# The experts' query projection on tokens that are not yet scaled, with the scaling moved to VectorE beside it

## The chip, the cores and the metric

The kernel runs on one core of one Trainium2 chip. The metric is the device time of one execution in microseconds (us); lower is better. A core has a tensor engine (TensorE; PE in the profile, with PEld for its weight loads), a vector engine (VectorE, DVE), a scalar engine (ScalarE, ACT), GpSimd (POOL) and a sync engine whose queue starts most of the transfers (SyncE, SP). They run side by side and wait for one another with semaphores.

## The reference

One step of a hybrid encoder for 256 prompt tokens and 64 sample tokens of width 1024. Two layers follow one another, each with a mixer, a cross attention and a mixer of experts (PEER). Only the last matters here:

```python
xp = xp + peer(rmsnorm(xp, g_ffn[i]), w_peer_q[i], peer_keys[i], peer_u[i], peer_v[i])

q = (xb @ w_q).reshape(Tb, PEER_HEADS, 2, PEER_HALF)          # 8 heads, 2 halves of 128
s = jnp.einsum('thpc,hpnc->thpn', q, sub_keys)                # 128 keys a half
sv, si = lax.top_k(s, PEER_TOPK)                              # 16 of 128, twice a head
cand = sv[:, :, 0, :, None] + sv[:, :, 1, None, :]            # 256 sums
top, pos = lax.top_k(cand, PEER_TOPK)                         # 16 experts a head
gate = jax.nn.softmax(top, axis=-1)
act = jax.nn.gelu(jnp.einsum('td,thkd->thk', xb, ue))
```

Here `rmsnorm` divides each token by the root of its mean square and multiplies it by a gain row. The sample tokens go through the same code.

## The kernel before

All large products are computed in three matmuls: each operand is split into an upper part (rounded) and a lower part (the rest), and upper times upper, upper times lower and lower times upper are summed in PSUM. Weights are split on the chip in quarters of a 128-column block: ScalarE copies the upper part (line 1405), GpSimd subtracts it to give the lower part (line 721, `lower_parts`), and TensorE runs six matmuls a quarter (`split_block`, lines 829 to 831). Four quarters are held at a time, so a quarter's place comes free when TensorE has used it. Tokens are held transposed, 8 blocks of 128 features by 320 tokens, in `uT_hi` and `uT_lo`.

A layer's part around the change runs in this order. The attention's output projection `xo` (`token_major`, lines 861 to 869) adds two column halves to the tokens `x` on VectorE (`add_to_x`, lines 1633 and 1636). Then comes the norm `fn`: ScalarE sums squares and takes the root (lines 1216, 1217, behind a table load at 1222), VectorE scales each row by the reciprocal and the gain (`scale_rows`, line 1618), TensorE transposes (line 811), ScalarE copies the upper part out of PSUM (line 1230) and VectorE subtracts (line 1625). Then sixteen blocks of the query projection `pq` alternate with sixteen key products (line 1092), one block behind. VectorE searches each key product for its best sixteen (`best16`, `choose`, from line 1910), then the sums (from 1928), then builds the gate values (to 2034); ScalarE takes their exponentials between expert blocks. TensorE goes on with the expert blocks `up`; before the 34th of them it transposes the picks (line 1106), which VectorE needs for one-hot matrices (line 2039 on). The rest of the experts (`gb`, `ur`, then the values) follows.

Jobs of TensorE are numbered in the order of `STAGES`. Jobs for VectorE go round four PSUM banks (`DBANKS`), jobs for ScalarE round four others (`ABANKS`); job n waits until job n - 4 has been emptied (`d_bank`, `a_bank`). The order on each engine is the order in which the program is written. GpSimd's queue also holds the loads of the gain rows (`gain_load`); in layer 0 the one for a later norm waits there for the scaled rows, ahead of the projection's splits.

## Time and profile before

| | us |
|---|---|
| median of 3 runs | 2386.66 |
| lowest and highest | 2384.74, 2390.9 |
| the profiled execution | 2388.59 |
| its span in the trace | 2387.0 |
| TensorE busy | 2339.0 (98% of the span) |
| VectorE, ScalarE, GpSimd busy | 1471.1, 1262.9, 1442.9 |

The profile is of one execution on the chip. A page shows busy shares, a strip of the span in forty slices, the transfers, the chain of work that ended last and the costliest groups of instructions; other views show the instructions in order of time, groups by line, waits, and busy time by stretch. Times in the trace start at the span's start, and the execution's own time is 1.59 us more than the span. TensorE's ends are modelled, so a start is safer to read than a duration. The granted clock is a share of the full 2.4 GHz.

### The profile page before, as it was taken

What the parts mean: (1) busy time and instruction counts of PE and PEld (TensorE: products, weight loads), DVE (VectorE), ACT (ScalarE), POOL (GpSimd) and SP (SyncE); (2) the same over time, 40 slices, a digit from 0 to 9 for tenths busy, and PEclk for the clock granted to TensorE, in tenths of its full rate; (3) what the DMA queues carried; (4) which work ended last, traced back from release to release, by engine and by line L of the source; (5) the groups of instructions that cost most, each with busy time, mean ns of one, the idle gap of its engine ahead of it and who ended that gap; (6) DMA issues with size and microseconds to landing.
All of it is one profiled execution on the core that took longest, in us unless ns stands there. A gap on an engine that the chain in (4) does not pass through costs nothing.

```text
span 2387.0 us, 42926 instructions
## 1 busy us (share of the span) xinstructions
PE 2339.0 (98%) x13862; PEld 2093.0 (88%) x13862; DVE 1471.1 (62%) x3037; ACT 1262.9 (53%) x2864; POOL 1442.9 (60%) x1819
## 2 busy tenths in 40 slices
...
GB/s 221 121 106 75 208 141 124 89 166 151 256 274 285 259 274 246 322 346 335 349 327 295 142 141 115 83 155 151 253 288 268 269 272 247 315 349 322 358 337 157
DMA packets 219901, 548.72 MB, mean 230 GB/s; under 512 B 49601, under 2 KB 135617, under 8 KB 194446
## 3 DMA queue, kind: packets, MB, share of 16 engines
...
## 4 chain that ended last, share of the span: by engine, by line
PE 73%; POOL 15%; issue 8%; DVE 1%; ACT 1%; POOLq 1%; DMA 0%; SPq 0%; ACTq 0%; DVEq 0%
PE psum L1070 29%; POOL w_split L721 14%; PE psum L829 9%; PE psum L830 9%; PE psum L831 9%; PE psum L864 5%; PE psum L869 3%; PE psum L1129 2%; PE psum L1025 1%; PE psum L1043 1%; POOL w_split L472 1%; PE psum L861 1%; POOLq L720 1%; ACT w_split L1262 0%; PE psum L1173 0%
## 5 line engine op out<-in xcount | busy, mean ns | idle before, releaser
L721 POOL TENSOR_TENSOR w_split<-w_ring,w_split 128x256 fp32r<-128x256 f32 x1152 | 858.4, 760 | 198.8 <-ACT w_split L1405 132.1
L829 PE MATMUL psum<-uT_split,w_split 128*128 128x320 f32 x2560 | 806.3, 315 | 9.2 <-POOL w_split L472 4.7
L830 PE MATMUL psum<-uT_split,w_split 128*128 128x320 f32 x2560 | 795.5, 311 | 0.0
L831 PE MATMUL psum<-uT_split,w_split 128*128 128x320 f32 x2560 | 795.5, 311 | 0.0
L1405 ACT ACTIVATE w_split<-w_ring 128x256 fp32r<-128x256 f32 x1152 | 472.4, 418 | 463.7 <-PE psum L831 451.1
L829 PEld LDWEIGHTS psum<-uT_split,w_split 128*128 128x128 f32 x2560 | 483.9, 189 | 21.3 <-issue 8.8
L830 PEld LDWEIGHTS psum<-uT_split,w_split 128*128 128x128 f32 x2560 | 484.3, 189 | 0.1
L831 PEld LDWEIGHTS psum<-uT_split,w_split 128*128 128x128 f32 x2560 | 483.7, 189 | 0.0
L1070 PE MATMUL psum<-v_hl,p_hl 128*128 128x512 f32 x2064 | 482.5, 390 | 0.0
L1070 PEld LDWEIGHTS psum<-v_hl,p_hl 128*128 128x128 f32 x2064 | 387.1, 188 | 81.9 <-issue 1.6
L2080 DVE TENSOR_TENSOR arena<-arena 128x256 f32<-128x256 f32 x256 | 177.5, 730 | 324.4 <-ACT arena L1539 260.7
L472 POOL TENSOR_TENSOR w_split<-w_ring,w_split 128x256 fp32r<-128x256 f32 x348 | 258.4, 760 | 154.5 <-ACT w_split L1262 143.4
L1522 ACT ACTIVATE v_hl<-w_ring 128x1024 fp32r<-128x1024 f32 x172 | 182.3, 1060 | 227.0 <-PE psum L1070 206.9
L1262 ACT ACTIVATE w_split<-w_ring 128x256 fp32r (+1 forms) x416 | 157.6, 412 | 235.3 <-PE psum L869 164.9
L2091 DVE TENSOR_TENSOR v_hl<-w_ring,v_hl 128x1024 fp32r<-128x1024 f32 x172 | 211.4, 1229 | 98.4 <-ACT v_hl L1522 87.2
L1070 PE MATMUL psum<-uT_split 128*128 128x512 f32 x1008 | 242.2, 390 | 0.0
L1070 PEld LDWEIGHTS psum<-uT_split 128*128 128x128 f32 x1008 | 189.2, 188 | 39.3 <-DVE uT_split L2086 0.2
L755 POOL DMA_INDIRECT cst<-acts,cst x128 | 141.7, 1107 | 39.0 <-issue 39.0
L749 POOL DMA_INDIRECT w_ring<-peer_v,cst x64 | 81.9, 1280 | 113.2 <-DVE psum L2013 103.0
L1522 ACT ACTIVATE uT_split<-w_ring 128x1024 fp32r<-128x1024 f32 x84 | 89.1, 1060 | 113.1 <-PE psum L1070 98.5
L749 POOL DMA_INDIRECT arena<-peer_v,cst x64 | 67.3, 1052 | 114.6 <-DVE psum L2013 106.7
L2091 DVE TENSOR_TENSOR uT_split<-w_ring,uT_split 128x1024 fp32r<-128x1024 f32 x84 | 103.0, 1227 | 48.7 <-ACT uT_split L1522 48.7
...
## 6 DMA issues: line engine op xcount, KB each, us to landing
w_ring<-peer_u SPq DMA_DIRECT2D x128, 1024.0 KB, 5.1
w_ring<-peer_v SPq DMA_DIRECT2D x256, 512.0 KB, 5.6
...
```

Source lines behind the costliest of these rows:

```text
L472: eng.tensor_tensor(dst, raw, chunk_quarter(name, local, i, q, 0)[1].bitcast(F32), ALU.subtract).then_inc(w_lo_ready, 1)
L721: pool.tensor_tensor(split_pair(q, 1), quarter(raw, m, q), split_pair(q, 0).bitcast(F32), ALU.subtract).then_inc(w_lo_ready, 1)
L749: pool.indirect_dma_start(out=row_slot[k % SLOTS], out_offset=None, in_=t_in["peer_v"].rearrange("l b p k d -> (l b p k) d"), in_offset=ba ...
L829: pe.matmul(bank[:, 0:TOK], hi, uT_hi[:, k, :], start=k == 0, stop=False)
L830: pe.matmul(bank[:, 0:TOK], hi, uT_lo[:, k, :], start=False, stop=False)
L831: last = pe.matmul(bank[:, 0:TOK], lo, uT_hi[:, k, :], start=False, stop=k == KD - 1)
L1070: last = pe.matmul(psum[:, 2 + 2 * t + n, :], lhs, vh[:, part, n * 512:(n + 1) * 512], start=False, stop=False, skip_group_check=True)
L1262: act.activation(dst, raw, ACT.Copy).then_inc(w_hi_ready, 1)
L1405: act.activation(split_pair(q, 0), quarter(raw, m, q), ACT.Copy).then_inc(w_hi_ready, 1)
L1522: act.activation(vhl[b % 3][:, 0, :], v_raw[b % 4], ACT.Copy).then_inc(vhi_ready, 1)
L2080: return dve.tensor_tensor(halves_of, halves_of, g_blocks[buffer][:, :, r // 2, :, r % 2], ALU.mult)
L2091: dve.tensor_tensor(vhl[b % 3][:, 1, :], v_raw[b % 4], vhl[b % 3][:, 0, :].bitcast(F32), ALU.subtract).then_inc(v_split, 1)
```

## The change

The gain row is applied to the tokens as each column half of `xo` is added, but not the norm. The first halves are transposed on TensorE within the second chunk of `xo`, the second halves after four quarters of the projection; both are split into `xT_hi` and `xT_lo`, which lie over two buffers of a later stage. The projection runs on these. Its first four blocks are done in halves: features 0 to 511 of all four, then the rest. Row statistics are made by VectorE, ScalarE takes only the square roots (its table is loaded before `xo`), and TensorE spreads the reciprocals over all partitions with a small product after thirteen of the first sixteen quarters (`spread_norm`). VectorE then adds upper and lower part into a PSUM bank, multiplies by the norm and splits again into `uT_hi` and `uT_lo` for the expert blocks, two feature blocks at a time in two banks (`norm_tokens`), and only then searches. Key products follow four blocks behind the projection, and four stand at the end. Scores are searched unscaled; the exponential of the gates applies the norm as its scale.

```diff
--- before.py
+++ after.py
@@ -52,12 +52,12 @@
-    ("fn0", 6, 0), ("pq0", HP, HP), ("up0", 0, AHEAD), ("slot0", 2, 0), ("gb0", 0, 5 * GB), ("ur0", 0, LATE),
+    ("fh0", 0, 4), ("fn0", 4, 0), ("pq0", HP + 2, HP), ("up0", 0, AHEAD), ("slot0", 2, 0), ("gb0", 0, 5 * GB), ("ur0", 0, LATE),
@@ -139,6 +139,20 @@
+FIRST_PQ = [(m, 2 * half + q) for half in range(2) for m in range(4) for q in range(2)]
+KEYS_BEHIND = 4
...
+def key_job(l, m):
+    return DJ[f"pq{l}"] + 2 + m
@@ -256,13 +270,14 @@
-        p_hl = sb("p_hl", 2 * 2 * NP_, F32R)
-        v_hl = sb("v_hl", 2 * 2 * D, F32R)
+        hl = sb("hl", 2 * 2 * D + 2 * 2 * NP_, F32R)
+        v_hl, p_hl = hl[:, 0:2 * 2 * D], hl[:, 2 * 2 * D:]
...
+        pairs_sb = sb("sample_pairs", KD * 2 * NS, F32R)
@@ -345,6 +360,9 @@
+        xT_hi, xT_lo = view(hl, 0, KD, TOK), view(hl, KD * TOK, KD, TOK)
+        row_stat, row_mean_var, rstd_rows = view(arena, 18432, 3, 12), view(arena, 18480, 3, 2), view(arena, 19456, 3, P)
+        rstd_spread = arena[:, 18560:18560 + TOK]
@@ -721,9 +743,18 @@
-                with pool.Fori(0, 2) as i:
-                    for m in range(8):
-                        lower_parts(i, 8, m, W[(WC[f"pq{l}"] + m // 4) % 2], m % 4)
+                if l == 0:
+                    gain_load(5)
+                else:
+                    gain_load(9)
+                for s, (m, q) in enumerate(FIRST_PQ):
+                    pool.wait_ge(w_hi_ready, split_base(l, 0) + s + 1)
+                    pool.tensor_tensor(split_pair(s % 4, 1), quarter(W[WC[f"pq{l}"] % 2], m, q), split_pair(s % 4, 0).bitcast(F32),
+                                       ALU.subtract).then_inc(w_lo_ready, 1)
+                if l == 0:
+                    gain_load(6)
+                for m in range(4, HP):
+                    lower_parts(None, 0, m, W[(WC[f"pq{l}"] + m // 4) % 2], m % 4)
@@ -1044,8 +1078,22 @@
-                for c in range(2):
-                    token_major(f"xo{l}", f"xo{l}", c, TILES, base=3 * c, k_ready=lambda k: features[k] + 1)
+                def turn_first_half(k):
+                    if k in (2, 3, 4):
+                        t = k - 2
+                        pe.wait_ge(first_half_ready, 3 * l + t + 1)
+                        turn_half(l, 0, t, a_bank(AJ[f"fh{l}"] + t)).then_inc(a_filled, 2 if t == 2 else 1)
+                token_major(f"xo{l}", f"xo{l}", 0, TILES, k_ready=lambda k: features[k] + 1)
+                token_major(f"xo{l}", f"xo{l}", 1, TILES, base=3, after_row=turn_first_half)
+            def turn_half(l, half, t, bank):
+                rows = TILES[t][1]
+                for b in range(4):
+                    lo = half * 512 + b * P
+                    last = pe.transpose(bank[:, b * P:b * P + rows], u[0:rows, t, lo:lo + P], ident[0:rows, 0:rows])
+                return last
@@ -1076,22 +1124,59 @@
-                u_transposes(f"fn{l}", norm)
+                def turn_second_half(t):
+                    pe.wait_ge(u_ready, 3 * norm + t + 1)
+                    turn_half(l, 1, t, d_bank(DJ[f"fn{l}"] + t)).then_inc(d_filled, 2 if t == 2 else 1)
+                def key_products(m):
+                    pe.wait_ge(a_emptied, AJ[f"pq{l}"] + m + 1)
+                    bank = d_bank(key_job(l, m))
+                    for t, (off, rows) in enumerate(TILES):
+                        at_row = NS * (m // 2 % 2) if t == 2 else 0
+                        last = pe.matmul(bank[at_row:at_row + rows, t * P:(t + 1) * P], pqT[:, m % 8, off:off + rows],
+                                         keysT[:, m, :], start=True, stop=True)
+                    last.then_inc(d_filled, 1)
+                def spread_norm():
+                    pe.wait_ge(rows_ready, 3 * l + 3)
+                    bank = d_bank(DJ[f"pq{l}"])
+                    for t, (off, rows) in enumerate(TILES):
+                        last = pe.matmul(bank[:, off:off + rows], rstd_rows[0:rows, t, :], ident[0:rows, 0:rows], start=True, stop=True)
+                    last.then_inc(d_filled, 2)
+                pe.wait_ge(a_emptied, AJ[f"fh{l}"] + 4)
+                banks = {}
+                for s, (m, q) in enumerate(FIRST_PQ):
+                    if s == 4:
+                        turn_second_half(0)
+                        turn_second_half(1)
+                    if s == 6:
+                        turn_second_half(2)
+                    if s == 8:
+                        pe.wait_ge(d_emptied, DJ[f"fn{l}"] + 4)
+                    if q == 0:
+                        banks[m] = a_bank(AJ[f"pq{l}"] + m)
+                    pe.wait_ge(w_lo_ready, split_base(l, 0) + s + 1)
+                    for kk in range(2):
+                        k = 2 * q + kk
+                        hi, lo = split_pair(s % 4, 0)[:, kk, :], split_pair(s % 4, 1)[:, kk, :]
+                        pe.matmul(banks[m][:, 0:TOK], hi, xT_hi[:, k, :], start=k == 0, stop=False, skip_group_check=True)
+                        pe.matmul(banks[m][:, 0:TOK], hi, xT_lo[:, k, :], start=False, stop=False, skip_group_check=True)
+                        last = pe.matmul(banks[m][:, 0:TOK], lo, xT_hi[:, k, :], start=False, stop=k == KD - 1, skip_group_check=True)
+                    last.then_inc(quarter_used if q < 3 else a_filled, 1)
+                    if (m, q) == (2, 2):
+                        spread_norm()
...
+                for m in range(4, HP):
+                    split_block(None, 0, split_base(l, m), a_bank(AJ[f"pq{l}"] + m), parts=(xT_hi, xT_lo))
+                    key_products(m - KEYS_BEHIND)
+                for m in range(HP - KEYS_BEHIND, HP):
+                    key_products(m)
+                pe.wait_ge(tokens_split, KD * (l + 1))
@@ -1372,11 +1457,25 @@
+                act.activation(small[:, 54:55], one_c, ACT.Sqrt)
...
-                upper(f"xo{l}", 1)
+                upper_chunk(f"xo{l}", 1, 0)
+                upper_chunk(f"xo{l}", 1, 1, lambda i: first_halves(l, ((), (0, 1), (2,))[i]))
+            def first_halves(l, tiles):
+                for t in tiles:
+                    bank, hi, lo = turned_half(l, 0, t)
+                    act.wait_ge(a_filled, AJ[f"fh{l}"] + t + 1 + t // 2)
+                    act.activation(hi, bank, ACT.Copy).then_inc(turned_hi, 1)
+            def second_half(l, t):
+                bank, hi, lo = turned_half(l, 1, t)
+                act.wait_ge(d_filled, DJ[f"fn{l}"] + t + 1 + t // 2)
+                act.activation(hi, bank, ACT.Copy).then_inc(turned_hi, 1)
@@ -1417,16 +1513,69 @@
-                upper_pq(0, DJ[f"xo{l}"] + 5)
-                copy_transposes(f"fn{l}", TILES)
-                for m in range(HP):
...
+                def first_pq(s):
+                    c = WC[f"pq{l}"]
+                    m, q = FIRST_PQ[s]
+                    if s == 0:
+                        act.wait_ge(w_loaded[c % 2], 16 * (c // 2 + 1))
+                        act.wait_ge(quarter_used, used_base(l, 0))
+                    elif s == 2:
+                        act.wait_ge(d_filled, DJ[f"xo{l}"] + 6)
+                    elif s >= 4:
+                        slot_free(s)
+                    act.activation(split_pair(s % 4, 0), quarter(W[c % 2], m, q), ACT.Copy).then_inc(w_hi_ready, 1)
...
+                for s in range(8):
+                    first_pq(s)
+                second_half(l, 0)
+                second_half(l, 1)
+                first_pq(8)
+                first_pq(9)
+                second_half(l, 2)
+                first_pq(10)
+                first_pq(11)
+                act.wait_ge(square_mean_ready, 3 * l + 3)
+                act.activation(std[:, 0:2], ss[:, 0:2], ACT.Sqrt, bias=eps_c)
+                act.activation(std[0:NS, 2:3], ss[0:NS, 2:3], ACT.Sqrt, bias=eps_c[0:NS, :]).then_inc(std_ready, 3)
+                for s in range(12, 14):
+                    first_pq(s)
+                keep_pq(0)
+                first_pq(14)
+                first_pq(15)
+                keep_pq(1)
+                fifth_pq(0)
+                fifth_pq(1)
+                keep_pq(2)
+                fifth_pq(2)
+                fifth_pq(3)
+                keep_pq(3)
+                for m in range(4, HP):
+                    if m + 1 < HP:
+                        upper_pq(m + 1, AJ[f"pq{l}"] + m)
+                    else:
+                        upper_u(None, 0, 0, 0, AJ[f"pq{l}"] + m, 0)
+                    keep_pq(m)
@@ -1460,10 +1609,10 @@
-                act.activation(s_gate, s_gate, ACT.Exp).then_inc(exp_ready, 1)
+                act.activation(s_gate, s_gate, ACT.Exp, scale=rstd[:, 2:3]).then_inc(exp_ready, 1)
...
-                    act.activation(picked[:, t, 2, :], picked[:, t, 2, :], ACT.Exp).then_inc(exp_ready, 1)
+                    act.activation(picked[:, t, 2, :], picked[:, t, 2, :], ACT.Exp, scale=rstd[:, t:t + 1]).then_inc(exp_ready, 1)
@@ -1875,7 +2024,87 @@
-                add_to_x(f"xo{l}")
+                def weigh_half(half, t):
+                    rows, cols = TILES[t][1], slice(half * 512, half * 512 + 512)
+                    dve.wait_ge(d_emptied, DJ[f"xo{l}"] + 3 * half + t + 1)
+                    dve.tensor_tensor(u[0:rows, t, cols], x[0:rows, t, cols], gain[0:rows, gidx % 2, cols], ALU.mult
+                                      ).then_inc(u_ready if half else first_half_ready, 1)
+                def lower_half(half, t):
+                    bank, hi, lo = turned_half(l, half, t)
+                    dve.wait_ge(turned_hi, TURNED[f"fn{l}"] + 3 * half + t + 1)
+                    dve.tensor_tensor(lo, bank, hi.bitcast(F32), ALU.subtract
+                                      ).then_inc(d_emptied if half else a_emptied, 2 if t == 2 else 1)
+                def half_stats(half, t):
+                    rows = TILES[t][1]
+                    step.mark(dve.bn_stats(row_stat[0:rows, t, 6 * half:6 * half + 6], x[0:rows, t, half * 512:half * 512 + 512]))
+                gidx = 4 if l == 0 else 8
+                add_to_x(f"xo{l}", (0,))
+                dve.wait_ge(gain_loaded[gidx % 2], 16 * ((gidx + 1) // 2))
+                for t in range(3):
+                    weigh_half(0, t)
+                for t in range(3):
+                    half_stats(0, t)
+                for t in range(3):
+                    lower_half(0, t)
+                add_to_x(f"xo{l}", (1,), (0, 1))
+                weigh_half(1, 0)
+                weigh_half(1, 1)
+                add_to_x(f"xo{l}", (1,), (2,))
+                weigh_half(1, 2)
+                lower_half(1, 0)
+                lower_half(1, 1)
+                half_stats(1, 0)
+                half_stats(1, 1)
+                lower_half(1, 2)
+                half_stats(1, 2)
+                step.after(0)
+                for t, (off, rows) in enumerate(TILES):
+                    step.mark(dve.bn_aggr(row_mean_var[0:rows, t, :], row_stat[0:rows, t, :]))
+                for t, (off, rows) in enumerate(TILES):
+                    step.upto(2 - t)
+                    mean, var = row_mean_var[0:rows, t, 0:1], row_mean_var[0:rows, t, 1:2]
+                    dve.scalar_tensor_tensor(out=ss[0:rows, t:t + 1], in0=mean, scalar=mean, in1=var, op0=ALU.mult, op1=ALU.add
+                                             ).then_inc(square_mean_ready, 1)
+            def norm_rows(l):
+                dve.wait_ge(std_ready, 3 * (2 + 3 * l) + 3)
+                for t, (off, rows) in enumerate(TILES):
+                    step(dve.reciprocal(rstd[0:rows, t:t + 1], std[0:rows, t:t + 1]))
+                    if t == 2:
+                        step.mark(dve.tensor_copy(rstd[NS:P, 2:3], rstd[0:NS, 2:3]))
+                    dve.tensor_copy(rstd_rows[0:rows, t, :], rstd[0:rows, t:t + 1].to_broadcast([rows, P])).then_inc(rows_ready, 1)
+            def norm_tokens(l):
+                n = DJ[f"pq{l}"]
+                step(dve.tensor_copy(rstd_spread, full(n)[:, 0:TOK]))
+                whole = [psum[:, DBANKS[(n + k) % 4], 0:TOK] for k in range(2)]
+                for b in range(0, KD, 2):
+                    if b:
+                        dve.wait_ge(tokens_split, KD * l + b)
+                    for k in range(2):
+                        step.mark(dve.tensor_tensor(whole[k], xT_hi[:, b + k, :].bitcast(F32), xT_lo[:, b + k, :].bitcast(F32), ALU.add))
+                    for k in range(2):
+                        step.upto(1)
+                        step.mark(dve.tensor_tensor(whole[k], whole[k], rstd_spread, ALU.mult))
+                    for k in range(2):
+                        step.upto(1)
+                        step.mark(dve.tensor_copy(uT_hi[:, b + k, :], whole[k]))
+                    for k in range(2):
+                        step.upto(1 - k)
+                        dve.tensor_tensor(uT_lo[:, b + k, :], whole[k], uT_hi[:, b + k, :].bitcast(F32), ALU.subtract
+                                          ).then_inc(tokens_split, 1)
+                dve.wait_ge(tokens_split, KD * (l + 1))
+                dve.sem_inc(d_emptied, 2)
```

## Rows read from the trace of the kernel before

**Rows 1.** The page, first part: busy time, share of the span and instructions of each engine.

```profile
PE 2339.0 (98%) x13862; PEld 2093.0 (88%) x13862; DVE 1471.1 (62%) x3037; ACT 1262.9 (53%) x2864; POOL 1442.9 (60%) x1819
```

**Rows 2.** Stretches: us; busy PE, PEld, DVE, ACT, POOL; granted clock; DMA share; GB/s.

```profile
380.00:383.70 3.70, 0.13 (x1) 0.00 (x0) 3.63 (x7) 3.20 (x7) 0.00 (x0) 1.00 0.86 324
383.70:389.60 5.90, 4.45 (x25) 3.49 (x25) 5.80 (x11) 4.83 (x13) 2.81 (x5) 0.57 0.74 282
389.60:394.50 4.90, 4.90 (x18) 4.90 (x19) 0.42 (x3) 0.83 (x2) 1.99 (x3) 0.50 0.05 18
...
399.05:464.42 65.37, 65.32 (x434) 60.52 (x432) 52.87 (x309) 28.74 (x72) 42.50 (x58) 1.00 0.27 98
464.42:581.82 117.40, 116.84 (x795) 116.41 (x795) 106.42 (x310) 70.46 (x201) 97.56 (x131) 1.00 0.45 151
...
1458.20:1461.90 3.70, 0.13 (x1) 0.00 (x0) 3.63 (x7) 3.20 (x7) 0.00 (x0) 1.00 0.82 327
```

**Rows 3.** Timeline of TensorE: start, duration, line, operands; idle time before in brackets.

```profile
379.74 0.40 PE L869 MATMUL psum<-w_split,p_hl 128*64 128x512 f32 x1
...
389.58 0.61 PE L829 MATMUL psum<-uT_split,w_split 128*128 128x320 f32 x1 [1.04 <-POOL w_split L721]
...
399.05 0.97 PE L1092 MATMUL psum<-arena 128*128 128x128 f32 x6
399.94 0.42 PE L829 MATMUL psum<-uT_split,w_split 128*128 128x320 f32 x1
```

**Rows 4.** Timeline of VectorE, two copies in the attention, then the search of key products.

```profile
341.37 0.88 DVE L1870 COPY arena<-psum 128x320 f32<-128x320 f32 x2
...
400.15 0.42 DVE L1910 COPY arena<-psum 128x256 f32<-128x256 f32 x1 [10.03 <-PE psum L1092]
...
418.84 0.43 DVE L1910 COPY arena<-psum 128x256 f32<-128x256 f32 x1
...
422.73 0.42 DVE L1910 COPY arena<-psum 128x256 f32<-128x256 f32 x1 [0.68 <-PE psum L1092]
...
427.25 0.42 DVE L1910 COPY arena<-psum 128x256 f32<-128x256 f32 x1 [1.31 <-PE psum L1092]
...
437.02 0.42 DVE L1910 COPY arena<-psum 128x256 f32<-128x256 f32 x1
...
473.84 1.72 DVE L1928 TENSOR_TENSOR arena<-arena 128x256 f32<-128x256 f32 x2
```

**Rows 5.** Timeline of VectorE from the gate values to the first one-hot blocks.

```profile
572.46 0.29 DVE L2034 TENSOR_TENSOR shared<-shared,arena 128x128 f32<-128x128 f32 x1
582.19 0.75 DVE L2039 CAST shared<-psum 128x256 f16<-128x256 f32 x2 [9.44 <-PE psum L1106]
...
600.24 0.69 DVE L2064 TENSOR_TENSOR arena<-psum,shared 128x1024 f16<-128x1024 f16 x1 [13.13 <-PE psum L831]
```

**Rows 6.** View of waits: who waited for whom, total, times, longest.

```profile
DVE shared L2039 <- PE psum L1106: 18.9, 2, 9.4
```

**Rows 7.** Chain that ended last: transposes of the attention's tokens.

```profile
270.12 2.04 PE psum L1009 x16
```

**Rows 8.** Timelines of GpSimd and VectorE at 515 us.

```profile
514.75 8.60 POOL L721 TENSOR_TENSOR w_split<-w_ring,w_split 128x256 fp32r<-128x256 f32 x10
...
516.63 4.37 DVE L1928 TENSOR_TENSOR arena<-arena 128x256 f32<-128x256 f32 x5
```

**Rows 9.** Timeline of ScalarE before the attention products, and its table load after xo0.

```profile
334.71 0.72 ACT L1262 ACTIVATE w_split<-w_ring 128x256 fp32r<-128x256 f32 x2 [0.58 <-PE psum L869]
335.34 1.06 ACT L1370 ACTIVATE arena<-psum 128x512 f32<-128x512 f32 x2
...
377.36 1.28 ACT L1222 ACT_TABLE_LOAD   x1
```

**Rows 10.** Groups by line of VectorE, 400 to 560 us: busy, mean ns, idle before.

```profile
L1966 DVE COPY psum<-arena 128x320 f32<-128x320 f32 x1 | 0.5, 478 | 0.0
```

**Rows 11.** Line 1928 by itself: ns min/median/max, first and last start.

```profile
L1928 DVE TENSOR_TENSOR arena<-arena x40: 411/957/964, 473.8 to 1598.6; 128x256 f32<-128x256 f32 x40
```

95 lines of the change are left out of this document (47 added, 48 removed).

## Prediction

> **What bounds the kernel now.** The page first: TensorE is busy 98% of the span, every other engine at most 62% [rows 1]. A change can only take away TensorE's idle time or slow matmuls, so the second view is the table by stretches around the place that the diff touches [rows 2]. Between the output projection of the attention and the query projection TensorE does 0.13 us of work in 3.70 us, and then runs at a mean granted clock of 0.57 and 0.50 (the lower of its two levels, 1.2 GHz) until about 394.5 us. In layer 1 the same stretch has the same 0.13 us. The timeline shows the edges: the last matmul of xo0 starts at 379.74, the first of the projection at 389.58 [rows 3]; between them lie the norm, the transposes and their split. The stage from 380.0 to the end of the last key product at 464.42 takes 84.4 us.
>
> The third view is VectorE's timeline behind it, because the change loads that engine. VectorE searches sixteen key products, one after the other [rows 4], and ends its gate values at 572.75; it then waits 9.44 us for TensorE's transposes of the picks [rows 5], which stand behind the 33rd expert block. The view of waits counts two such waits, 18.9 us together, one a layer [rows 6]. So VectorE has 9.4 us to spare in each layer, and TensorE waits for it at that point as soon as the spare time is used up.
>
> **The change, part by part, for one layer.** *TensorE's own work.* A block of 24 matmuls costs 117.40/33 = 3.56 us [rows 2]; a key product costs 0.89 us by itself (399.05 to 399.94, [rows 3]) and 0.96 us within the 4.52 us cadence that its arrivals show (422.73 to 427.25, [rows 4]). Sixteen of each are 57.0 + 15.4 us. The 24 transposes were in the gap and now stand among the matmuls: 16 at 0.128 us (2.04/16 at full clock, [rows 7]) and 8 of half the width, about 2.7 us, half in xo0 and half after four quarter blocks. The new product that spreads the norm over partitions is priced as one key product, 0.9 us. Without any wait the stage then ends at 380.0 + 76.0 = 456.0 instead of 464.4: 8.4 us gained. That includes the slow clock, since the old stretch is taken by its measured length: 18 instructions in 4.90 us at the low level, 0.27 us each, against 795 in 117.40 us, 0.148 us [rows 2].
>
> *Weights.* The first projection blocks are split by ScalarE and GpSimd while xo0 still runs. GpSimd needs 0.86 us a quarter (8.60/10, [rows 8]), TensorE 0.89. The first two slots come free before xo0's last row of weights, two quarters are then ready when TensorE arrives, and GpSimd keeps the pace: 0 us, up to 0.7 us if the first comes late. Moving the gain load for the next layer behind sixteen quarters takes a wait out of GpSimd's queue in layer 0.
>
> *The table load.* ScalarE's load of the square root's table (1.28 us) moves ahead of the weights of xo0. There it stands in front of the weights at 334.71 and the copies of the last value chunk at 335.34, without which TensorE's attention products can't start. ScalarE waits 0.58 us just before [rows 9], which leaves at most 0.7 us; I charge 0.3. Without that cover it would be 1.28 us. The bounds are 0 and 1.28.
>
> *Norm.* Row statistics now run on VectorE behind the second half of the tokens, and ScalarE takes two square roots. Some sixteen small instructions must end before the thirteenth quarter does (about 5 us later). At 0.3 us each they do; at the 0.44 us of a far larger copy (0.88 us for two of 320 columns, [rows 4]) they are 2 us late, and TensorE stands at the spread product. I charge nothing and keep 2 us for the upper end.
>
> *VectorE's new work.* One copy and 32 instructions over 128x320: eight adds of two SBUF operands into PSUM, eight multiplications, eight copies, eight subtractions. The trace has no such chain. From below: a 320-column copy into PSUM lasts 0.48 us [rows 10], and two such copies out of PSUM take 0.88 us [rows 4], so the second starts 0.40 us after the first; 33 at 0.40 us and four waits between pairs make 14 us. From above: 0.48 us each, 16 us, and what GpSimd does to the adds. The additions of two SBUF operands at line 1928 take 957 ns in the median and 411 ns at best [rows 11]; five of them start one GpSimd instruction apart, 4.37 us in all, while GpSimd does ten in 8.60 us, undisturbed [rows 8]. So an add next to a running split pays up to 0.55 us: eight are 4.4 us, 20.4 us in all. GpSimd is busy 42.50 of 65.37 us in this stage [rows 2], so I charge 0.65 x 0.55 = 0.35 us an add, 2.8 us: **16.8 us, between 14 and 20.4**.
>
> The Trainium skill, "SBUF — State Buffer", section "Who interferes with whom", says that a VectorE instruction with two SBUF inputs and a GpSimd instruction that reads SBUF exclude one another for a whole instruction. The trace agrees as far as VectorE goes (957 against 411 ns); that GpSimd would be held up as well does not show in its ten splits. By that rule GpSimd would be the one that loses wherever the add comes first.
>
> *Where it ends.* TensorE starts the projection at 380.0 + 1.3 + 0.3 = 381.6 and has done thirteen quarters, the second transposes and the spread product at 381.6 + 11.6 + 1.3 + 0.9 = 395.4. VectorE's scaling runs from 395.5 to 412.3 (409.5 to 415.9). Key product 2 needs the bank that this frees; TensorE stands before it at 381.6 + 7 x 3.56 + 1.3 + 0.9 + 1.9 = 410.6. It waits 1.7 us (0 to 5.3). Behind it in TensorE's queue are all later blocks; what waits for them is everything. That leaves 8.4 - 0.3 - 1.7 = 6.4 us on TensorE's side.
>
> VectorE's search starts about 0.7 us after the scaling, at 413.0. Without waits its rows cost 3.21 us (422.73 less 418.84, less the wait of 0.68), 3.21 (427.25 less 422.73, less 1.31), 9.77 for the next two with the two small copies behind them (to 437.02): 16.2 us for four, 64.8 us for sixteen [rows 4]. Before, the sixteen took from 400.15 to 473.84, so 8.9 us of waits stood between them. After, they end at 477.8: VectorE comes 4.0 us later (1.2 to 7.6), although its search begins 12.9 us later. Key products run four blocks behind, so the products are always there first; the last of them waits at most 0.5 us for a bank.
>
> *The meeting point.* The spare 9.4 us minus 4.0 us leave 5.4 us (1.8 to 8.2). TensorE could come 6.4 us earlier, so it waits about 1 us for the picks; the gain is the smaller number, **5.4 us a layer, 10.8 us for both**. After the meeting point the stages are unchanged and move as a whole: VectorE's next wait, 13.13 us, is for TensorE again [rows 5]. The sum against its own execution: 2388.59 - 10.8 = 2377.8; that execution is 1.93 us above the median of the three runs, so the forecast is 2386.66 - 10.8 = **2375.9 us**.
>
> **Rivals.** *The adds cost nothing and TensorE is the limit.* Scaling then takes 14 us, the spare time covers it, and the gain is 8.1 us a layer: 2370.5. For it: the splits pause after each key product, and products four blocks behind leave gaps. Against it: line 1928 almost always pays. *The scaling is slow and eats the spare time.* At 20.4 us, 1.8 us a layer are left: 2383.1, which can't be told from no change (0.3% is 7.2 us, about what a measurement of this kernel can tell). Against it: its copies leave PSUM, as the cheap ones do. *VectorE becomes the path: slower.* If not only the adds but the multiplications and subtractions, each with one SBUF input, paid 0.55 us (24 instructions), scaling would take 14 + 13.2 = 27.2 us and VectorE would be 14.4 us late, 5.0 us beyond the spare time: 2396.7. This decides from 22.2 us of scaling on. Against it: the subtractions of before already run beside GpSimd's splits. *The port takes GpSimd's time.* If GpSimd lost 0.4 us at each of eight adds and six gain products, the weights would be 5.6 us late and TensorE idle for most of it, since 0.86 against 0.89 us gives no room: about 1 us left a layer, 2384. Line 1928 speaks against it. The rule of the Trainium skill's "SBUF — State Buffer" quoted above speaks for it.
>
> **How the numbers follow.** Forecast 0.60; TensorE the limit 0.17; scaling slow 0.11; port 0.05; slower 0.07. The forecast's own range is 2370 to 2380. The range for 8 in 10 takes in the first rival, less the 2 us by which the fastest run shown lies below the median, and the upper bound of the scaling: 2368 to 2383. Faster by over 0.3% (below 2379.5) are the first two, 0.77; within 0.3%, the next two, 0.16; slower 0.07.
>
> **What would show it.** Right: from xo's end to the last key product TensorE has no idle time over 0.5 us but one of 1 to 2 us before the third key product, at full clock throughout; the scaling of tokens spans 15 to 18 us with adds near 0.9 us; VectorE's wait at the picks is gone and TensorE waits there about 1 us in each layer. Wrong: adds of 0.45 us and a VectorE that still waits at the picks (first rival); a wait of over 4 us at either place, after which the granted clock would fall as it did after 3.7 us in [rows 2]; or waits of TensorE for GpSimd's splits.

## The result and the profile after

| | before | after |
|---|---|---|
| median of the runs taken together (8 and 8), us | 2390.3 | 2375.43 |
| lowest and highest, us | 2384.74, 2392.42 | 2371.99, 2380.01 |
| profiled execution, its span, us | 2388.59, 2387.0 | 2372.98, 2371.3 |

The ratio is 0.994, 95% interval 0.993 to 0.995: faster by 14.9 us. The forecast was 2375.9 us, from a gain of 10.8. That the time was met to 0.5 us is luck: the gain is 4.1 us larger than forecast, and the kernel before has a median of 2390.3 us over eight runs where the three shown before gave 2386.66, 3.6 less; the two errors cancel. The gain lies nearer to the first rival's 16.2 us than to the forecast's 10.8.

The page after, first part, answers to [rows 1]:

```profile
PE 2331.7 (98%) x13874; PEld 2084.9 (88%) x13874; DVE 1505.9 (64%) x3141; ACT 1255.7 (53%) x2850; POOL 1442.6 (61%) x1819
```

TensorE's share is 98% again, with 7.3 us less work by these records; VectorE has 34.8 us more. The stretches of layer 0 from the end of `xo0` to the end of the key products, in the columns of [rows 2]:

```profile
378.66:389.00 10.34, 10.34 (x72) 9.79 (x71) 10.21 (x19) 5.53 (x13) 9.24 (x12) 1.00 0.62 241
389.00:399.05 10.05, 10.05 (x70) 9.86 (x69) 7.94 (x20) 6.05 (x17) 8.21 (x12) 1.00 0.53 194
399.05:410.00 10.95, 10.27 (x69) 9.16 (x67) 10.54 (x27) 4.74 (x12) 7.85 (x10) 1.00 0.16 65
410.00:455.40 45.40, 45.40 (x300) 41.60 (x300) 43.22 (x259) 18.00 (x45) 26.56 (x36) 1.00 0.26 94
```

No stretch shows the lower level any more; the only idle time up to the last key product is the 0.68 us in the third row. TensorE's timeline there shows the last matmul of `xo0` and the first of the projection (line 1166), the product that spreads the norm (1147) and the third key product (1138):

```profile
378.66 0.40 PE L901 MATMUL psum<-w_split,sample_pairs 128*64 128x512 f32 x1
378.89 0.39 PE L1166 MATMUL psum<-hl,w_split 128*128 128x320 f32 x1
...
391.95 0.97 PE L1147 MATMUL psum<-cst,arena 128*128 128x128 f32 x6
...
408.99 1.04 PE L1138 MATMUL psum<-arena 128*128 128x128 f32 x6 [0.68 <-DVEq L2107]
```

The projection begins 0.23 us after the last matmul of `xo0`, counted from start to start, where 9.84 us passed before [rows 3]. VectorE's timeline, from the norm's last row over the scaling (2089 to 2104) and two groups of candidate sums (2157, line 1928 before) to the picks (2268, line 2039 before):

```profile
391.19 0.41 DVE L2083 COPY arena<-small 64x128 f32<-64x128 f32 x1
392.96 0.49 DVE L2089 COPY arena<-psum 128x320 f32<-128x320 f32 x1 [1.36 <-PE psum L1147]
393.48 1.49 DVE L2095 TENSOR_TENSOR psum<-hl 128x320 f32<-128x320 f32 x2
...
397.38 1.84 DVE L2095 TENSOR_TENSOR psum<-hl 128x320 f32<-128x320 f32 x2
...
401.64 1.45 DVE L2095 TENSOR_TENSOR psum<-hl 128x320 f32<-128x320 f32 x2
...
405.50 0.90 DVE L2095 TENSOR_TENSOR psum<-hl 128x320 f32<-128x320 f32 x2
...
487.40 3.38 DVE L2157 TENSOR_TENSOR arena<-arena 128x256 f32<-128x256 f32 x5
...
500.60 3.37 DVE L2157 TENSOR_TENSOR arena<-arena 128x256 f32<-128x256 f32 x5
...
572.70 0.76 DVE L2268 CAST shared<-psum 128x256 f16<-128x256 f32 x2 [5.04 <-PE psum L1191]
```

The scaling runs from 392.96 to 408.8 us. At the picks VectorE still waits 5.04 us for TensorE, where it waited 9.44 [rows 5, 6]; in layer 1 it waits 4.23.

To compare kernels I take one length from the view of single lines: from the first score product of a layer's attention (297.2 us in layer 0 after, 300.2 before) to TensorE's transposes of the picks (572.2 and 581.7). It holds all that the change touches and little else. Each row is of one trace, from starts given to 0.1 us; kernels that differ only where nothing waits agree within 0.2 us (before and its phase shifted; after and its late table load). The medians come from several chips; each ratio is to runs of before on the same chip and compares kernels more safely.

| kernel | layer 0, us | layer 1, us | median of runs, us | ratio to before |
|---|---|---|---|---|
| before | 281.5 | 281.8 | 2390.3 | 1 |
| after | 275.0 | 274.0 | 2375.43 | 0.994 |
| before, kept busy in part | 281.7 | 281.7 | 2388.93 | 1.0001 |
| before, kept busy throughout | 279.1 | 279.5 | 2383.42 | 0.9977 |
| quarters in order | 281.1 | 280.8 | 2387.41 | 0.9983 |
| VectorE plus 8 | 275.9 | 275.1 | 2377.56 | 0.9948 |
| VectorE plus 20 | 279.5 | 278.5 | 2387.42 | 0.9997 |
| no additions | 274.0 | 274.0 | 2371.95 | 0.993 |
| phase shifted | 276.8 | 277.6 | 2384.33 | 0.998 |
| before, phase shifted | 281.5 | 281.8 | 2389.37 | 0.9997 |
| keys three behind | 280.0 | 279.5 | 2386.13 | 0.9992 |
| keys five behind | 277.6 | 275.6 | 2378.0 | 0.9957 |
| third key later | 274.5 | 274.1 | 2376.81 | 0.9947 |
| table load late | 275.1 | 274.2 | 2376.37 | 0.9952 |

So the change gives 6.5 us in layer 0 and 7.8 in layer 1, 14.3 together. The two traces differ elsewhere too: after is 3.0 us ahead when the attention of layer 0 begins, and takes 798.3 us from the picks to the next layer's scores where before took 796.7. Such differences come without the change too: the unchanged kernel, kept busy in part, reaches that attention at 297.5 us and takes 800.8 us for the other stretch.

### The profile page after: what moved, and what is told of

Same layout as the page of the kernel before. It is cut to its first block, busy times and chain, and to the rows that moved or that the text cites. A ratio compares the mean times of both kernels' runs of the same rounds, so it can differ in the third digit from the quotient of the medians.

```text
span 2371.3 us, 42850 instructions
## 1 busy us (share of the span) xinstructions
PE 2331.7 (98%) x13874; PEld 2084.9 (88%) x13874; DVE 1505.9 (64%) x3141; ACT 1255.7 (53%) x2850; POOL 1442.6 (61%) x1819
## 4 chain that ended last, share of the span: by engine, by line
PE 84%; POOL 7%; issue 4%; DVE 2%; ACT 2%; DMA 1%; POOLq 0%; SPq 0%; ACTq 0%; DVEq 0%
PE psum L1118 29%; PE psum L861 13%; PE psum L862 12%; PE psum L863 12%; POOL w_split L743 6%; PE psum L896 5%; PE psum L901 3%; PE psum L1214 2%; PE psum L1059 1%; PE psum L1077 1%; POOL w_split L500 1%; PE psum L1138 1%; ACT w_split L1347 1%; PE psum L893 1%; DMA w_ring<-peer_v 0%
## 5 line engine op out<-in xcount | busy, mean ns | idle before, releaser
L743 POOL TENSOR_TENSOR w_split<-w_ring,w_split 128x256 fp32r<-128x256 f32 x1120 | 838.9, 765 | 177.6 <-ACT w_split L1502 115.5
L861 PE MATMUL psum<-uT_split,w_split 128*128 128x320 f32 x2304 | 720.0, 313 | 7.5 <-POOL w_split L500 4.7
L862 PE MATMUL psum<-uT_split,w_split 128*128 128x320 f32 x2304 | 712.9, 309 | 0.0
L863 PE MATMUL psum<-uT_split,w_split 128*128 128x320 f32 x2304 | 712.8, 309 | 0.0
L1502 ACT ACTIVATE w_split<-w_ring 128x256 fp32r<-128x256 f32 x1112 | 456.6, 418 | 443.0 <-PE psum L863 431.1
L1118 PE MATMUL psum<-hl 128*128 128x512 f32 x2064 | 482.7, 389 | 0.1
L1118 PEld LDWEIGHTS psum<-hl 128*128 128x128 f32 x2064 | 386.9, 188 | 82.5 <-issue 1.6
L861 PEld LDWEIGHTS psum<-uT_split,w_split 128*128 128x128 f32 x2304 | 433.4, 188 | 14.6 <-POOL w_split L500 6.2
L862 PEld LDWEIGHTS psum<-uT_split,w_split 128*128 128x128 f32 x2304 | 433.6, 188 | 0.1
L863 PEld LDWEIGHTS psum<-uT_split,w_split 128*128 128x128 f32 x2304 | 433.4, 188 | 0.0
L500 POOL TENSOR_TENSOR w_split<-w_ring,w_split 128x256 fp32r<-128x256 f32 x348 | 260.0, 765 | 153.3 <-ACT w_split L1347 141.9
L1671 ACT ACTIVATE hl<-w_ring 128x1024 fp32r<-128x1024 f32 x172 | 182.3, 1060 | 225.4 <-PE psum L1118 201.6
L1347 ACT ACTIVATE w_split<-w_ring 128x256 fp32r (+1 forms) x416 | 157.5, 412 | 231.6 <-PE psum L901 162.1
L2320 DVE TENSOR_TENSOR hl<-w_ring,hl 128x1024 fp32r<-128x1024 f32 x172 | 211.5, 1230 | 97.7 <-ACT hl L1671 87.2
```

What stands on the lines that cost most here:

```text
L500: eng.tensor_tensor(dst, raw, chunk_quarter(name, local, i, q, 0)[1].bitcast(F32), ALU.subtract).then_inc(w_lo_ready, 1)
L743: pool.tensor_tensor(split_pair(q, 1), quarter(raw, m, q), split_pair(q, 0).bitcast(F32), ALU.subtract).then_inc(w_lo_ready, 1)
L861: pe.matmul(bank[:, 0:TOK], hi, part_hi[:, k, :], start=k == 0, stop=False)
L862: pe.matmul(bank[:, 0:TOK], hi, part_lo[:, k, :], start=False, stop=False)
L863: last = pe.matmul(bank[:, 0:TOK], lo, part_hi[:, k, :], start=False, stop=k == KD - 1)
L1118: last = pe.matmul(psum[:, 2 + 2 * t + n, :], lhs, vh[:, part, n * 512:(n + 1) * 512], start=False, stop=False, skip_group_check=True)
```

## The experiments

**Where the gain comes from.** First the kernel before with TensorE kept busy in the gap, by matmuls that nobody reads:

```diff
             def peer(l, norm):
+                bank = a_bank(AJ[f"pq{l}"])
+                for _ in range(20):
+                    pe.matmul(bank[:, 0:TOK], uT_hi[:, 1, 0:P], uT_hi[:, 0, :], start=True, stop=True)
                 u_transposes(f"fn{l}", norm)
```

> The kernel before, with twenty matmuls of 128x320 whose result nobody reads between the output projection of the attention and the transposes of the norm (20 x 0.148 = 3.0 us of the 3.6 us that TensorE waits there). The wait itself stays. Theory: of the change's gain a part is the clock alone, since TensorE ran 10.2 us at the lower level behind that wait in both layers. With the clock kept up the transposes take 2.1 + 0.6 instead of 3.4 + 1.2 us and the first 18 matmuls 2.7 instead of 4.9 us: 4.1 us a layer at most; where the splits of tokens and weights are late instead, 2 us. So 4 to 8 us faster than before, 2382 to 2386 us. Rival: the clock does not follow the activity, and the time is that of before or up to 1 us longer.

Measured: 2388.93 us, ratio 1.0001 (0.9989 to 1.0013). The theory missed; the time is the rival's, but not for its reason. TensorE's timeline and a stretch, and the transposes of before:

```profile
377.25 3.08 PE L1081 MATMUL psum<-uT_split 128*128 128x320 f32 x20
381.05 1.09 PE L811 MATMUL psum<-cst,arena 128*128 128x128 f32 x8 [0.71 <-DVE arena L1621]
382.44 1.09 PE L811 MATMUL psum<-cst,arena 128*128 128x128 f32 x8 [0.30 <-DVE arena L1621]
384.63 0.97 PE L811 MATMUL psum<-cst,arena 64*128 64x64 f32 x8 [1.10 <-DVE uT_split L1628]
386.87 0.61 PE L829 MATMUL psum<-uT_split,w_split 128*128 128x320 f32 x1 [1.27 <-POOL w_split L721]
```

```profile
389.00:393.00 4.00, 4.00 (x18) 4.00 (x17) 0.00 (x0) 1.09 (x3) 1.93 (x3) 0.56 0.00 0
```

```profile
383.76 3.36 PE L811 MATMUL psum<-cst,arena 128*128 128x128 f32 x16 [3.63 <-DVE arena L1618]
```

The clock did stay up for the transposes: sixteen now take two times 1.09 us, where they took 3.36. But TensorE then waited 1.10 and 1.27 us for the splits, and the projection began 9.85 us after the start of the last matmul of `xo0` (377.02), as before (9.84): the norm's chain through the other engines sets that time. And behind these waits the clock was at the lower level again, for the first 21 matmuls. So every wait was filled:

```diff
+                fill(25)
                 for t, (off, rows) in enumerate(TILES):
...
+                    fill((2, 7, 9)[t])
```

> The kernel before with matmuls of 128x320 whose result nobody reads in every wait of TensorE between the output projection and the query projection: 25 ahead of the transposes, 2 and 7 between them, 9 behind them. With the first alone the transposes ran at full clock, but the projection began as late as before (9.45 us after the last matmul of xo0) and its first 21 matmuls ran at the lower level. Theory: the norm's chain through VectorE, ScalarE and GpSimd sets where the projection begins, and the clock costs only what follows it: 21 matmuls at 0.27 instead of 0.148 us, 2.5 us a layer. So the projection begins 9.4 us after xo0 again, at full clock, and the time is 5 us below before, 2384 us. Rival: the filling delays the transposes by as much as it gains, 2389 us or more.

Measured: 2383.42 us, ratio 0.9977 (0.9967 to 0.9987): 6.0 us faster, 2.3 to 2.4 us a layer in the table. The stretches of the transposes and the first projection blocks:

```profile
381.00:387.00 6.00, 5.85 (x43) 5.20 (x42) 5.02 (x11) 3.82 (x11) 3.37 (x5) 1.00 0.51 199
387.00:393.00 6.00, 6.00 (x44) 6.00 (x43) 0.00 (x0) 3.11 (x9) 4.82 (x7) 1.00 0.01 3
```

At full clock throughout, with nothing useful in the gap, this is the clock's share: 2.4 of 6.5 us in layer 0, 2.3 of 7.8 in layer 1. The rest of the gain, by this difference, is the gap itself.

Next the changed kernel with the order by halves undone (ScalarE's copies moved to match):

```diff
-FIRST_PQ = [(m, 2 * half + q) for half in range(2) for m in range(4) for q in range(2)]
+FIRST_PQ = [(m, q) for m in range(4) for q in range(4)]
...
-                    if s == 4:
+                    if s == 2:
                         turn_second_half(0)
                         turn_second_half(1)
-                    if s == 6:
                         turn_second_half(2)
-                    if s == 8:
                         pe.wait_ge(d_emptied, DJ[f"fn{l}"] + 4)
...
-                    if (m, q) == (2, 2):
+                    if s == 12:
                         spread_norm()
```

> The changed kernel, but the first four projection blocks take their quarters block by block, so that the third quarter already needs the second half of the tokens (the norm is spread behind twelve quarters as before). Theory: it is the order by halves that fills TensorE's gap. TensorE does two quarters behind the output projection, 1.8 us, and waits until the second half is weighed, turned and split, some 4.5 us; the clock falls behind it, which costs about 2 us more. 4.5 to 7 us a layer are lost, 2384 to 2389 us. Rival: taking the norm out of the chain is what pays, and the halves are worth little: under 2 us a layer, 2379 us or less.

Measured: 2387.41 us, ratio 0.9983 (0.9974 to 0.9992), as the theory had it. TensorE's waits there, and the stretch behind them:

```profile
387.20 0.46 PE L1095 MATMUL psum<-cst,arena 64*128 64x64 f32 x4 [1.39 <-DVE arena L2026]
...
390.04 0.63 PE L1164 MATMUL psum<-hl,w_split 128*128 128x320 f32 x1 [2.37 <-DVE hl L2033]
```

```profile
388.00:395.00 7.00, 4.96 (x19) 4.96 (x20) 3.29 (x11) 1.53 (x5) 2.88 (x4) 0.51 0.07 26
```

The waits for the second half and the slow clock behind them take back 6.1 and 6.8 us a layer. With the norm out of the chain but the halves not separated, 0.4 and 1.0 us of a layer's gain are left.

**Who sets the end.** Extra work on VectorE, eight or twenty times in each layer, behind the candidate groups:

```diff
+                for _ in range(8):
+                    row_step(dve.max(v16[:, 2, 0:8], cand[:, 4, :]))
                 by_head = top.rearrange("p i (g t) k -> p (i g) t k", t=3)
```

> Eight extra maxima of 128x256 (about 0.41 us each and a short wait between them, 3.4 us a layer) on VectorE in the changed kernel, behind its last candidate group, where nothing but the picks is late by them. First theory: TensorE's own work sets the time and VectorE has 5.0 us (layer 0) and 4.2 us (layer 1) to spare at the picks, as its waits in the profile after show. Then these waits fall to about 1.6 and 0.8 us, TensorE does not wait for the picks, and the time stays that of the changed kernel, 2375 us within 1 us. Rival, the prediction's own: the picks are where the gain ends, so 3.4 us a layer come on top, 2382 us.

> Twenty such maxima, about 8.5 us a layer. First theory: the spare time is used up, TensorE waits 3.5 us at the picks of layer 0 and 4.3 us in layer 1, so about 8 us more than the changed kernel, 2383 us, and up to 2 us a layer on top if the clock falls behind waits of that length. Rival, the picks limit already: 17 us more, 2392 us. A third, that VectorE has far more to spare than its waits show: 2375 us.

Measured: 2377.56 us with eight (ratio 0.9948, 0.9935 to 0.9962), 2387.42 with twenty (0.9997, 0.9987 to 1.0006). TensorE's waits in layer 0 with eight, then with twenty, and a stretch of the latter:

```profile
PE psum L1191 <- DVE shared L2265: 1.0, 2, 0.8
```

```profile
PE psum L1191 <- DVE shared L2265: 4.3, 1, 4.3
```

```profile
575.00:582.00 7.00, 6.55 (x27) 6.29 (x28) 4.93 (x16) 0.96 (x3) 1.54 (x2) 0.53 0.25 103
```

VectorE has time to spare: with the picks as the limit, eight would have cost 7 us more than the changed kernel and twenty 18; they cost 2.1 and 12 by the medians, 2.0 and 9.0 by the table, which ends at the picks. But less than its waits show. Eight maxima took 3.66 us (from 525.67 to 529.3), and TensorE waited 1.0 us at the picks; of the changed kernel's wait of 5.04 us 1.4 should have been left. Of this wait 0.5 us are the transposes themselves: VectorE ends 4.5 us before they begin (567.65 and 572.17). And its work behind the maxima, 40.7 us in the changed kernel (527.00 to 567.65), had become 42.4 us (529.37 to 571.76). Single instructions of 128x64 took 0.73 us that had taken 0.18, here the changed kernel's and then the same one with eight, and others the reverse:

```profile
528.62 0.18 DVE L2178 TENSOR_SCALAR arena<-arena 128x64 uint32<-128x64 uint32 x1
```

```profile
529.92 0.73 DVE L2180 TENSOR_SCALAR arena<-arena 128x64 uint32<-128x64 uint32 x1
```

Twenty cost 4.5 us a layer and a stretch at a granted clock of 0.53, behind TensorE's 4.3 us of waiting.

The price of the additions, with copies in their place (the expert blocks then see tokens without their lower parts):

```diff
-dve.tensor_tensor(whole[k], xT_hi[:, b + k, :].bitcast(F32), xT_lo[:, b + k, :].bitcast(F32), ALU.add)
+dve.tensor_copy(whole[k], xT_hi[:, b + k, :].bitcast(F32))
```

> The changed kernel with VectorE's eight additions of two SBUF operands replaced by copies of the upper part alone (so the expert blocks see tokens without their lower parts). Theory: the additions pay for GpSimd's splits beside them, 1.45 to 1.84 us a pair against 0.90 us without; copies take 0.9 us a pair, the scaling falls from 15.8 to about 13.8 us, the 0.7 us wait before the third key product goes, and VectorE has 1 to 2 us more to spare at the picks, but the time is that of the changed kernel, 2375 us within 1 us. Rival: VectorE's scaling is on the path that sets the end, and the time falls by 2 us a layer, to 2371 us.

Measured: 2371.95 us, ratio 0.993 (0.9908 to 0.9952), an interval that overlaps the changed kernel's; in the table 1.0 us less in layer 0 and nothing in layer 1. The median stands at the rival's 2371 us, 3 us below the theory's, but the two traces differ by 0.8 us in their span (2370.5 against 2371.3): the 2 us a layer that the rival needs are not in them. The first pair of the scaling, then a split of GpSimd's beside it in the changed kernel and the same split here:

```profile
393.47 0.89 DVE L2095 COPY psum<-hl 128x320 f32<-128x320 f32 x2
```

```profile
394.53 1.03 POOL L743 TENSOR_TENSOR w_split<-w_ring,w_split 128x256 fp32r<-128x256 f32 x1 [0.33 <-ACT w_split L1542]
```

```profile
394.52 0.73 POOL L743 TENSOR_TENSOR w_split<-w_ring,w_split 128x256 fp32r<-128x256 f32 x1 [0.31 <-ACT w_split L1542]
```

A pair of copies takes 0.89 us in each of four; four pairs of additions took 5.68 us in layer 0 (rows of VectorE above; the fourth, at 0.90, fell in a pause of GpSimd's from 405.06 to 406.21), so GpSimd costs 2.1 us there. It pays as well: beside the additions a split takes up to 1.04 us, beside the copies 0.73 to 0.75. The scaling ends at 406.6 instead of 408.8 us.

**Why VectorE was early.** After the search VectorE needs 94.3 us to the end of the gate values (473.39 to 567.65), where it needed 98.9 (473.84 to 572.75). Of these 4.6 us, 3.2 are in the twenty sums of line 2157: 14.0 us against 17.1. GpSimd's splits after:

```profile
481.22 6.84 POOL L743 TENSOR_TENSOR w_split<-w_ring,w_split 128x256 fp32r<-128x256 f32 x8 [0.20 <-ACT w_split L1502]
488.87 13.27 POOL L743 TENSOR_TENSOR w_split<-w_ring,w_split 128x256 fp32r<-128x256 f32 x16 [0.81 <-ACT w_split L1502]
502.88 13.34 POOL L743 TENSOR_TENSOR w_split<-w_ring,w_split 128x256 fp32r<-128x256 f32 x16 [0.74 <-ACT w_split L1502]
```

It pauses from 488.06 (481.22 + 6.84) to 488.87 us and from 502.14 to 502.88. The groups at 487.40 and 500.60 lie across these pauses and take 3.38 us; that of [rows 8] ran beside splits without such a pause and took 4.37. To see whether the phase alone does this, four maxima behind the first group shift the others:

```diff
                     row_step.mark(dve.tensor_copy(tpos[:, i], i16[:, 0:6]))
                     row_step.after(0)
+                    if i == 0:
+                        for _ in range(4):
+                            row_step(dve.max(v16[:, 2, 0:8], cand[:, 4, :]))
```

> Four such maxima (1.7 us) behind the first of the four candidate groups of the changed kernel. In the profile after, each group's five additions of two SBUF operands run across one of GpSimd's pauses (488.06 to 488.87, 502.14 to 502.88, 516.22 to 516.96) and take 3.37 us; in that of before they ran beside GpSimd's splits without a pause and took 4.4 us. Theory: the additions' time is a matter of this phase. Shifted by 1.7 us, groups two to four fall behind the pauses and take about 4.4 us each, so VectorE is late by 1.7 + 3 x 1.0 = 4.7 us and its wait at the picks of layer 0 falls from 5.0 to about 0.3 us; the time stays at 2375 us within 1.5 us. Rival: the additions are shorter for another reason (where their operands lie, what else is moved), stay at 3.4 us a group, and the wait falls to 3.3 us.

The maxima and the next three groups:

```profile
487.13 1.82 DVE L2169 MAX8 arena<-arena 128x8 f32<-128x256 f32 x4
488.98 4.16 DVE L2157 TENSOR_TENSOR arena<-arena 128x256 f32<-128x256 f32 x5
...
503.44 4.41 DVE L2157 TENSOR_TENSOR arena<-arena 128x256 f32<-128x256 f32 x5
...
518.21 4.42 DVE L2157 TENSOR_TENSOR arena<-arena 128x256 f32<-128x256 f32 x5
```

Measured: 2384.33 us, ratio 0.998 (0.997 to 0.9989). The groups grew by 0.8 to 1.1 us, as the theory had it; the rival's 3.4 us is out. The time the theory missed by 9 us, since its sum was too small: the groups' pitch was 14.5 to 14.8 us instead of 13.2, so the other instructions between them were slower too, the spare time was used up, and TensorE waited 1.9 and 2.8 us at the picks. By the medians 1.8 us of work a layer cost 9 us in all, by the table 5.4 (its trace is of the fastest of nine runs, 2380.81 us). And the reverse, the same edit with eighteen maxima in the kernel before, to bring its groups onto the pauses:

> The kernel before with eighteen extra maxima (8.3 us) on VectorE behind the first of its four candidate groups. Its groups of five additions began at 488.4, 502.5 and 516.6 us, beside GpSimd's splits; GpSimd's pauses are at 497.8 to 498.6, 511.9 to 512.6 and 526.0 to 526.7 us. Theory: shifted by 8.3 us the groups fall across the pauses, as they do in the changed kernel, and take 3.4 us instead of 4.4 us, and the group's other instructions 0.3 us less; so of 8.3 us only about 4.5 us arrive at the picks, and VectorE's wait there falls from 9.4 to about 5 us. The time is that of before, 2389 us. Rival: the phase has nothing to do with it, and the wait falls to 1.1 us.

```profile
485.49 8.29 DVE L1940 MAX8 arena<-arena 128x8 f32<-128x256 f32 x18
493.81 2.97 DVE L1928 TENSOR_TENSOR arena<-arena 128x256 f32<-128x256 f32 x5
...
506.62 3.37 DVE L1928 TENSOR_TENSOR arena<-arena 128x256 f32<-128x256 f32 x5
...
519.81 3.92 DVE L1928 TENSOR_TENSOR arena<-arena 128x256 f32<-128x256 f32 x5
...
579.32 0.76 DVE L2042 CAST shared<-psum 128x256 f16<-128x256 f32 x2 [4.22 <-PE psum L1106]
```

Measured: 2389.37 us, ratio 0.9997 (0.9987 to 1.0007). The three groups take 10.26 us, where they took 12.78 (3.93, 4.48 and 4.37), and 8.29 us of work arrive at the picks as 5.2: the wait falls from 9.44 to 4.22 us, in layer 1 to 4.15. The rival's 1.1 us is out. Kernels that change nothing behind the search show the phase as well: the part from the first sum to the end of the gate values takes 94.3 and 95.1 us in the two layers of the changed kernel, 97.0 and 97.7 with the key products three blocks behind, 96.1 and 95.1 with five (both below). With three, every group of sums takes 4.4 us, as this one of layer 0:

```profile
502.34 4.37 DVE L2159 TENSOR_TENSOR arena<-arena 128x256 f32<-128x256 f32 x5
```

**The distance of the key products.**

```diff
-KEYS_BEHIND = 4
+KEYS_BEHIND = 3
...
+                for m in range(4 - KEYS_BEHIND):
+                    key_products(m)
                 for m in range(4, HP):
```

> The changed kernel with its key products three blocks behind instead of four. Theory: what the distance of four buys is time for VectorE's scaling, which holds the bank of the third key product until about 408.9 us in layer 0. The third key product then comes to TensorE's queue about 4.5 us earlier, at some 404.5 us, and TensorE waits 4 to 5 us for the bank in each layer, with a stretch at half clock behind it that costs 2 to 4 us more: 12 to 18 us in all, 2387 to 2393 us. Rival: TensorE is not the limit there and makes up for the wait, since the picks come when VectorE has them: 2375 us.

Measured: 2386.13 us, ratio 0.9992 (0.9981 to 1.0004). TensorE's waits before the key products in layer 0, and the stretch behind:

```profile
PE psum L1138 <- DVEq L2109: 4.3, 1, 4.3
```

```profile
409.00:413.00 4.00, 3.86 (x15) 3.34 (x16) 3.57 (x21) 0.23 (x1) 0.00 (x0) 0.57 0.00 0
```

It waits 4.3 us (3.6 in layer 1), then runs at a mean of 0.57: 5.0 and 5.5 us a layer, a little less than expected, for one block of distance.

```diff
-KEYS_BEHIND = 4
+KEYS_BEHIND = 5
...
+                    if m >= KEYS_BEHIND:
-                    key_products(m - KEYS_BEHIND)
+                        key_products(m - KEYS_BEHIND)
```

> The changed kernel with its key products five blocks behind. Theory: the 0.7 us that TensorE waits before the third key product of layer 0 goes, VectorE still finds its first products ready when its scaling ends, and nothing else moves: 2375 us less 0.7, within 1 us. Rival: the products come too late for VectorE's search, its wait at the picks of 5.0 us shrinks by more than 2 us, and the time is the same or longer.

Measured: 2378.0 us, ratio 0.9957 (0.9939 to 0.9975). The 0.7 us went, and a longer wait came at the other end, which I had overlooked: one more product now stands at the end, and the last needs a bank that the search has not freed. TensorE's last key product of layer 0:

```profile
459.68 1.04 PE L1138 MATMUL psum<-arena 128*128 128x128 f32 x6 [1.99 <-DVEq L2144]
```

With the third product alone moved:

```diff
-                    key_products(m - KEYS_BEHIND)
+                    for late in {6: (), 7: (2, 3)}.get(m, (m - KEYS_BEHIND,)):
+                        key_products(late)
```

> The changed kernel with its third key product moved behind the next projection block, ahead of the fourth, and all others where they were. Theory: TensorE's last wait in the place of the change goes (0.7 us in layer 0), VectorE's search has two products to work on until then, and the last products stay where they were, so nothing else waits: 0.7 to 1 us less than the changed kernel, 2374 to 2375 us. Rival: VectorE's search reaches the third product before it is there and the wait moves to the picks: 2375 to 2376 us.

Measured: 2376.81 us, ratio 0.9947 (0.9935 to 0.996). The table has 0.5 us less in layer 0 and no less in layer 1; TensorE waits 0.4 us for a bank of the search instead. No measurable difference from the changed kernel, and no version here beats it by one, except that without the lower parts, if at all.

**The table load.** The line that loads it early is taken out, so that the load comes with the first root:

> The changed kernel without the early load of the square root's table, so that ScalarE loads it (1.28 us) right before the two square roots of the norm, at 389.2 us in layer 0. Theory: in the changed kernel the row of the norm is ready 0.3 us before TensorE's product that spreads it (391.6 and 391.95 us), so TensorE now waits about 1 us there in each layer, and the scaling and all behind it move with it: 2 to 2.6 us in all, 2377 to 2378 us. Rival: ScalarE's splits of weights stand behind the load as well and TensorE waits 2 us or more a layer, 2380 us; or the load costs nothing, since twelve quarters end later than the norm: 2375 us.

ScalarE's timeline there:

```profile
387.10 1.28 ACT L1558 ACT_TABLE_LOAD   x1
```

Measured: 2376.37 us, ratio 0.9952 (0.9936 to 0.9968). The load lies in the time for which ScalarE waits for the mean squares anyway (1.12 us after the change, ahead of the root at 389.22). Counted from the attention's scores the root (at 388.40) comes at 92.2 instead of 92.0 us. The theory had overlooked this wait; neither place costs anything.

## The prediction, point by point

*TensorE's own work, weights, table load, norm.* Right in the main. The gap and the slow clock are gone. By the end of the key products the layers are 6.8 and 8.1 us ahead, counted from the attention's scores (157.5 against 164.3, 156.6 against 164.7); without the wait of 0.7 us in layer 0 that is 7.5 and 8.1, where 8.4 was forecast. TensorE waits for no split of weights there; the load cost 0 of the 0.3 us charged (the lead of 3.0 us is the same before and behind it); the norm's last row is written by 391.60 us (391.19 + 0.41), 0.35 us ahead of the product that takes it.

*The scaling.* 16.8 us forecast, 15.8 and 15.0 measured, within 14 to 20.4. An addition's surcharge is 0.27 us in layer 0 (2.1/8), not 0.35. The Trainium skill's "SBUF — State Buffer", "Who interferes with whom", has the two-input additions and GpSimd's reads exclude one another; the trace agrees, on both engines: a pair of additions takes 0.90 us in GpSimd's pause and up to 1.84 beside its splits, a split 0.73 us beside copies and 1.03 beside additions.

*The port.* The prediction saw no loss of GpSimd's in the ten splits of [rows 8] and took 0.86 us a quarter from them as its need. But GpSimd began a split every 0.88 us there, TensorE's time for a quarter, and paused about 0.13 us between most of them, so neither follows. Splits that follow one another without a pause start 0.70 us apart (382.58, 383.27 and 383.97 us in the changed kernel). And GpSimd does lose time, up to 0.3 us beside an addition (1.03 against 0.73 us above) and about 0.45 beside VectorE's products with the gain, which run from 379.84 to 382.03 us (the split at 382.58, behind them, takes 0.72):

```profile
380.28 1.19 POOL L752 TENSOR_TENSOR w_split<-w_ring,w_split 128x256 fp32r<-128x256 f32 x1
```

So the port rival had that loss right. Its cost did not come, since 0.70 us a split against TensorE's 0.88 a quarter leaves the room that the prediction denied it: TensorE waits for no split from `xo0` to the last key product.

*The third key product.* 1.7 us forecast, 0.7 and 0 measured. TensorE's side: 6.4 us forecast, 6.5 and 7.8 measured.

*The meeting point.* This is the step that failed: "VectorE comes 4.0 us later", hence "it waits about 1 us for the picks". The rows that bear on it are VectorE's first sums behind the search, its last gate value and TensorE's transposes of the picks after the change, and the transposes before it:

```profile
473.39 2.09 DVE L2157 TENSOR_TENSOR arena<-arena 128x256 f32<-128x256 f32 x3
...
567.33 0.32 DVE L2263 TENSOR_TENSOR shared<-shared,arena 128x128 f32<-128x128 f32 x1
```

```profile
572.17 0.82 PE L1191 MATMUL psum<-cst,shared 128*128 128x128 f32 x6
```

```profile
581.66 0.82 PE L1106 MATMUL psum<-cst,shared 128*128 128x128 f32 x6
```

Counted from the attention's scores, VectorE ends its gate values at 270.5 us in layer 0 where it ended at 272.6, so 2.1 us earlier; in layer 1 at 270.3 against 272.9, 2.6 earlier. Two terms were off. Its search ends 2.5 us later in layer 0 (176.2 against 173.7) and 1.2 later in layer 1 (175.3 against 174.0), not 4.0: the scaling is 1.0 and 1.8 us shorter than forecast, and sixteen searches take 63.9 us instead of 64.8. And the part behind the search, which I carried over unchanged because its code is, takes 4.6 and 3.8 us less (94.3 and 95.1 us instead of 98.9). Its time depends on where it falls against GpSimd's pauses, and the two shifted kernels showed that this can be moved in either direction. So TensorE never waited at the picks, and the gain is TensorE's own side whole.

The first of the two terms nearly suffices for that. Before, VectorE's end (572.75) and the start of the transposes are 8.9 us apart; the 9.4 us that the prediction took as spare hold the transposes as well. With the search as it came and the later part at its old 98.9 us, 6.4 and 7.7 us would have been spare against the 6.5 and 7.8 by which TensorE came earlier: by this estimate, from the rows named, TensorE would have waited 0.1 us instead of 1. What the shorter later part gave is the 4.5 and 3.7 us that VectorE still has in hand.

*The rivals.* The first had the mechanism right, TensorE as the limit, for a reason that did not hold: the additions do pay. VectorE as the path did not happen, and the shift by 1.8 us shows how near it was: in that phase the later part took 100.6 us, 1.8 of it added work, so the phase alone cost 4.5 and 3.7 us, just what VectorE had in hand. TensorE's wait of 1.9 us in layer 0 is then about the added work itself; that TensorE would wait at the picks by the phase alone is not shown.

Not settled is why the phase fell well. The change does not choose it, and another edit ahead of the candidate groups can lose it: with the key products three blocks behind, 2.7 us of the 4.6 and of the 3.8 were gone.
